# Every sixteenth dot of the expert gather is handed from VectorE to GpSimd and ScalarE

### What does this kernel compute?

```python
def peer_ffn(h, w_pq, peer_keys, peer_u, peer_v):
    ...                                    # scores of the keys, top 16 pairs per head: idx, gate
    def one_block(args):                   # 128 tokens
        x_blk, i_blk, g_blk = args
        u = jnp.take(peer_u, i_blk, axis=0)
        a = jax.nn.gelu(jnp.einsum("td,thkd->thk", x_blk, u)) * g_blk
        v = jnp.take(peer_v, i_blk, axis=0)
        return jnp.einsum("thk,thkd->td", a, v)
    return lax.map(one_block, (hb, ib, gb)).reshape(B, S, D)
```

### What does the change do?

Sixteen of the 256 dots (steps 10, 26, ..., 250) leave VectorE. After it has issued gather n, GpSimd waits for row m = n - 2 if m is one of the sixteen, multiplies it by `h2` in place, and ScalarE sums the products with a copy that accumulates. VectorE skips these steps; its next dot waits for the sum and frees two buffers. ScalarE takes the sums in a fixed order among its other work: four before `exponentiate(0)`, four after it, one after every second turn of the loop over the first half (which is unrolled for that), the last before `exponentiate(1)`.

```diff
+    POOLED = range(10, NH * PH * TOPK, 16)
...
                 pool.wait_ge(freed, n + 1)
                 gather_row(nc, p, n, peer_u)
+                m = n - 2
+                if m in POOLED:
+                    pool.wait_ge(landed[m % GR], m // GR * 16 + 16)
+                    row = rows[:, m % GR, :]
+                    nc.gpsimd.tensor_tensor(row, row, p.h2[:, m // PICKS, :], ALU.mult).then_inc(multiplied, 1)
...
-                    dve.wait_ge(landed[n % GR], n // GR * 16 + 16)
-                    if n:
-                        dve.wait_ge(freed, n + GR - 1)
-                    nc.vector.tensor_tensor_reduce(out=junk[:, n % 2, :], in0=rows[:, n % GR, :], in1=p.h2[:, u // PH, :],
-                                                   scale=1.0, scalar=0.0, op0=ALU.mult, op1=ALU.add,
-                                                   accum_out=weight[:, n:n + 1]).then_inc(freed, 1)
+                    if n not in POOLED:
+                        dve.wait_ge(landed[n % GR], n // GR * 16 + 16)
+                        if n:
+                            dve.wait_ge(freed, n + GR - 1 - (n - 2 in POOLED))
+                        if n - 1 in POOLED:
+                            dve.wait_ge(summed_up, POOLED.index(n - 1) + 1)
+                        nc.vector.tensor_tensor_reduce(out=junk[:, n % 2, :], in0=rows[:, n % GR, :], in1=p.h2[:, u // PH, :],
+                                                       scale=1.0, scalar=0.0, op0=ALU.mult, op1=ALU.add,
+                                                       accum_out=weight[:, n:n + 1]).then_inc(freed, 1 + (n - 1 in POOLED))
...
+            def sum_products(first, end):
+                for j in range(first, end):
+                    n = POOLED[j]
+                    act.wait_ge(multiplied, j + 1)
+                    row = rows[:, n % GR, :]
+                    nc.scalar.activation(row, row, ACT.Copy, accum_out=weight[:, n:n + 1]).then_inc(summed_up, 1)
...
+            sum_products(0, 4)
             exponentiate(0)
+            sum_products(4, 8)
             copy_keys(0)
...
-            with act.Fori(0, P // 8 - 1) as g:
+            for g in range(P // 8 - 1):
                 for bank in range(2):
                     read_out(g, 0, bank)
                     hot_by_scalar(g * 16 + 8 * (bank + 3), 0, g * 8, 8 + 4 * bank, both)
+                if g % 2 == 1:
+                    sum_products(8 + g // 2, 9 + g // 2)
             for bank in range(2):
                 read_out(P // 8 - 1, 0, bank)
 
+            sum_products(15, 16)
             exponentiate(1)
```

More of the change, by code:

```diff
@@ L2068, in peer_stage @@
          iota_in, sums_in, x_back, gain_in, added, sums, mean_ready, rooted, normed, stored, final, piece_used,
-         pieces_indexed, slab_used) = core.new(
+         pieces_indexed, slab_used, multiplied, summed_up) = core.new(
             "dve_done", "rows_used", "shifted", "exponentiated", "gelued", "weighted", "picks_turned",
@@ L2072, in peer_stage @@
             "sums_in", "x_back", "gain_in", "x_added", "x_sums", "mean_ready", "rooted", "normed",
-            "stored", "final_steps", "pieces_used", "pieces_indexed", "expert_slabs_used")
+            "stored", "final_steps", "pieces_used", "pieces_indexed", "expert_slabs_used",
+            "rows_multiplied", "products_summed")
         cols_hot = core.new("cols_hot_low", "cols_hot_high")
```

### Where does the old version spend its time?

The page is one execution under the profiler, slowest core; times in us unless marked ns, Lnnn a source line. Parts: engine busy times, 40 slices in busy tenths (PEclk is TensorE's granted clock), DMA queues, the critical chain, the costliest instruction groups (busy, mean ns, idle before and its releaser), DMA issues. The chain is left out here.

```text
span 3233.2 us, 30451 instructions
## 1 busy us (share of the span) xinstructions
PE 2442.6 (76%) x10473; PEld 1867.0 (58%) x10473; DVE 2188.2 (68%) x3036; ACT 1107.1 (34%) x1880; POOL 823.7 (25%) x571
## 2 busy tenths in 40 slices
PE   6896999999999999999999996000034005999994
PEld 5765787888888887888778796000023004444441
DVE  3698546545454555564545558999999999565668
ACT  4434235344343445454555442000089105000000
POOL 0200000000010100000000002777766773644444
PEclk9998599999999999999999998555555558999997
DMA  8452065565656555655435564999999996999998
GB/s 241 156 169 91 7 203 176 189 195 183 193 184 194 181 195 173 201 172 176 153 122 183 175 213 185 420 397 386 393 394 394 389 404 217 376 409 410 409 409 344
DMA packets 277587, 813.19 MB, mean 252 GB/s; under 512 B 32601, under 2 KB 40001, under 8 KB 243424
## 3 DMA queue, kind: packets, MB, share of 16 engines
q1 hardware_dynamic: 203504, 408.87, 37.9%
q0 software_dynamic: 73728, 402.69, 31.4%
q10 hardware_dynamic: 240, 0.18, 0.0%
HBM read 807.48 MB, written 4.19 MB: 251 GB/s over the span
## 5 line engine op out<-in xcount | busy, mean ns | idle before, releaser
L194 DVE TENSOR_TENSOR wl<-ring,wh 128x1024 fp32r<-128x1024 f32 (+2 forms) x616 | 738.9, 1241 | 647.1 <-ACT wh L189 644.5
L189 ACT CAST wh<-ring 128x1024 fp32r<-128x1024 f32 (+2 forms) x616 | 609.7, 1040 | 702.7 <-PE ps L210 649.1
L208 PE MATMUL ps<-wh,th 128*128 128x512 f32 (+1 forms) x1632 | 641.5, 393 | 28.8 <-DVE wl L194 21.6
L1805 POOL DMA_INDIRECT expert_rows<-in_peer_u,index x256 | 481.7, 1882 | 626.7 <-PE ps L1891 437.8
L210 PE MATMUL ps<-wh,tl 128*128 128x512 f32 (+1 forms) x1632 | 634.4, 389 | 0.0
L209 PE MATMUL ps<-wl,th 128*128 128x512 f32 (+1 forms) x1632 | 634.3, 389 | 0.0
L2195 DVE CUSTOM_DVE_ANT_0 junk<-expert_rows,h 128x2048 f32<-128x2048 f32 x256 | 570.1, 2287 | 6.0 <-DMA expert_rows<-in_peer_u,index 5.1
L2218 DVE SCALAR_TENSOR_TENSOR x_and_pieces<-expert_pieces,const,x_and_pieces 128x1024 f32<-128x1024 f32 x256 | 327.8, 1283 | 170.1 <-DMA expert_pieces<-in_peer_v,piece_index 87.2
L2278 PE MATMUL ps<-expert_slabs,by_expert 128*128 128x512 f32 x1024 | 439.7, 592 | 0.7 <-ACT by_expert L2319 0.7
L208 PEld LDWEIGHTS ps<-wh,th 128*128 128x128 f32 x1632 | 308.0, 189 | 101.8 <-DVE wl L194 31.8
L210 PEld LDWEIGHTS ps<-wh,tl 128*128 128x128 f32 x1632 | 307.7, 189 | 63.6
(11 more groups left out here) (332 smaller groups left out, 2748.5 us busy)
## 6 DMA issues: line engine op xcount, KB each, us to landing
ring<-in_w_in SPq DMA_DIRECT2D x112, 1024.0 KB, 5.1
ring<-in_w_up SPq DMA_DIRECT2D x64, 1024.0 KB, 5.3
ring<-in_w_down SPq DMA_DIRECT2D x64, 1024.0 KB, 5.0
expert_slabs<-in_peer_v SPq DMA_DIRECT2D x128, 512.0 KB, 6.8
ring<-in_w_out SPq DMA_DIRECT2D x32, 1024.0 KB, 5.0
ring<-in_w_peer_q SPq DMA_DIRECT2D x16, 1024.0 KB, 5.2
ring<-in_w_ukv SPq DMA_DIRECT2D x8, 1024.0 KB, 5.3
ring<-in_w_uq SPq DMA_DIRECT2D x8, 768.0 KB, 4.6
```

The costliest lines, as they stand in the source:

```text
L189: self.nc.scalar.copy(self.wh[:, i % 2, two, 0:w], self.ring[:, i, two, 0:w]).then_inc(self.high_ready, 1)
L194: self.nc.vector.tensor_tensor(self.wl[:, i % 2, two, 0:w], self.ring[:, i, two, 0:w], self.wh[:, i % 2, two, 0:w].bitcast(F32), ALU.subtr ...
L208: mm(o, hi, wh, start=start and k == 0, stop=False)
L1805: nc.gpsimd.indirect_dma_start(p.rows[:, n % GR, :], None, peer_u, bass.IndirectOffsetOnAxis(ap=p.index[:, n:n + 1], axis=0)).then_inc(p.l ...
```

### How long did it take before?

| what | value |
| --- | --- |
| device time, median of 3 | 3234.27 us |
| the profiled execution: its span | 3233.2 us |
| VectorE busy over the span | 2188.2 us (68%) |
| GpSimd busy over the span | 823.7 us (25%) |
| the dots of u, first and last start | 1998.4 and 2675.4 us |
| VectorE busy from 2200 to 2300 us | 98.93 of 100 us |
| ScalarE busy from 2300 to 2400 and from 2400 to 2500 us | 46.73 and 98.16 of 100 us |
| GpSimd busy from 2200 to 2300 us | 69.55 of 100 us |
| DMA rate from 2200 to 2300 and from 2800 to 2900 us | 391 and 409 GB/s |
| a gather of u, from issue to landing: least, median, most | 5.8, 9.9, 15.3 us |

### Faster or slower?

The kernel now needs 2.2% more time.

| kernel | device time, median us (lowest to highest) | against before |
| --- | --- | --- |
| before, same chip | 3233.89 (3233.25 to 3235.56) | |
| with the change | 3303.97 (3303.34 to 3308.54) | ratio 1.0218, 95% interval 1.0203 to 1.0232 |

The change makes the kernel 70 us slower. The profiled execution after has a span of 3301.5 us. Its dots run from 1997.7 to 2746.1 us, where those before ran from 1998.4 to 2675.4 us: the last dot starts 70.7 us later, so the whole loss arises in the stretch of the dots.

The account below looks back on a forecast made before the run. The prediction took VectorE to bound the stretch of the dots: 29 us more for the 16 moved dots plus 5 us near the end, +34 us, gave 3268 us, range 3245 to 3295.

Parts of the forecast that it names:

- the side: Whether the changed kernel ends slower or faster: slower was given 0.84, faster 0.11, within 0.2% 0.05.
- 16 dots are 35 us of VectorE's work: In the stretch of the dots: removing 16 dots at 2.22 us each takes 35 us from VectorE.
- multiply and dot take turns: GpSimd's multiply and VectorE's dot, each with two SBUF inputs, do not overlap; the next dot stands still 3.4 to 4.2 us.
- four squares of 512 elements: Estimate of a 2048-element GpSimd multiply from squares seen in the trace, 0.85 to 1.04 us each, 3.4 to 4.2 us.
- the forecast's 4 us for each multiply: Each dot moved to GpSimd gives 2.2 us and costs about 4 us: 16 x 1.8 = 29 us more.
- the sums on ScalarE are beside the path: In the stretch of the dots: ScalarE's sums were taken not to delay VectorE, with no time added for them.
- 5 us near the end: After step 246, VectorE's `share(1)` needs `exponentiate(1)`, now behind the sum of row 250: 5 us allowed.
- the forecast's own sum: 29 us for the 16 moved dots and 5 us near the end: +34 us.
- The forecast's other side: If multiply and dot overlap freely, 35 us come off less 5 us, ending at 3204 us; a faster kernel was given 0.11.
- held-back gathers: GpSimd's wait for rows to land could hold back the gathers and add up to 25 us more.
- Multiplies that met the picking parts: Multiplies falling into VectorE's picking parts instead of beside dots would cost less, up to 15 us in all.

### Why was the prediction right about the side and too small by half?

The main cause of the measured 70 us: each of the 16 multiplies on GpSimd takes 4.5 us, twice the 2.2 us of the dot that it replaces, and VectorE stands still for most of it, either held in the middle of its own work or waiting for the sum that comes late. With the multiply cut to 16 of its 2048 elements, and all waits and sums left in, the kernel took 3239.5 us instead of 3304.0: 65 of the 70 us, 4.0 us for each multiply. Even then the kernel was 5 us slower than before, since VectorE waited 36.6 us more than before, against the 35.4 us of the removed dots.

- That 16 dots are 35 us of VectorE's work was right: the dots start 2.215 us apart. But no run took these 35 us off the kernel's time.
- That multiply and dot take turns was right. After the change six dots beside a multiply last 6.57 us instead of 2.29, 4.29 us longer. When GpSimd filled the rows with zeros for about as long, without reading, no dot took over 2.30 us; when the dots read their second input from PSUM, none took over 2.29 us, and the kernel came down by 35 us to 3268.7. The Trainium skill, "SBUF — State Buffer", section "Who interferes with whom", says that a VectorE instruction with two SBUF inputs contends with a GpSimd instruction that reads SBUF, not with one that only writes it; both runs agree. That this run ends where the forecast stood, at 3268 us, means nothing: it has other holds and waits than the forecast added up.
- The multiply was taken at 3.4 to 4.2 us, about four squares of 512 elements; it takes 4.49 us where nothing holds it. The Trainium skill, "GPSIMD Engine Reference", section "3.1 Elementwise — side-by-side cycle accounting", gives 4497 ns for a two-input addition of 2048 float32 elements; the 4492 ns of this trace agrees. As a cost to the kernel, the forecast's 4 us for each multiply met the 65 us that were measured, but in part by luck: only 44 us show as instructions that grew, not 16 x 4.3 = 69, and the other 20 us are waits that the length of the multiply made longer (57.0 us in place of 36.6).
- The step that failed is "the sums on ScalarE are beside the path": the forecast priced the handover at nothing, but for 5 us near the end. The dot behind a handed-over row waits for a chain of three engines: the row lands, GpSimd waits for a dot and multiplies, ScalarE sums for 1.9 us. VectorE's added waits came to 57.0 us, and to 36.6 us where the multiply was cut short: 17.6 us for sums, 12.8 us for `share(1)` (VectorE's scaling of the second half's expert weights) and 6.2 us for rows. With these 36.6 us in place of the 5, the forecast's own sum gives 66 us instead of 34.
- The longest wait of a dot for a sum is 15.4 us, for that of row 138: ScalarE was inside its loop until 2409.4 us, while the multiply had ended at 2400.6. The wait was 15.4 us too with the multiply cut to 16 elements, and 6.6 us with the loop's sums one turn earlier: it comes from the sum's place in ScalarE's order, not from the length of the multiply.
- The forecast's other side, 3204 us if multiply and dot overlap freely, has the same gap: with next to no multiply left to overlap, the kernel took 3239.5 us.
- The chain holds VectorE up without the hold too. With fills, which hold no dot, the waits for the sum rose to 50.9 us, and the kernel still took 3281.3 us. Hence of the 65 us some 42 come with the time that GpSimd takes (6 of them as holds of short instructions) and 23 with its reads; the split is that of these runs, since a dot that isn't held waits instead.
- The 5 us allowed for `share(1)` were 15.9 us: it comes behind step 246 but waits for the landing, multiply and sum of row 250. With its exponentials put ahead of that sum on ScalarE and the loop's sums one turn earlier, the wait was gone, but the kernel took 3297.0 us, only 7 us less, since waits for the last sum and for rows took its place.
- The held-back gathers were allowed up to 25 us beyond the predicted time. With the multiply two gathers later, GpSimd's waits for rows fell from 97 to 7 us and the kernel to 3286.0 us, 18 us less although the holds grew by 11 us: this belongs into the forecast itself, not its margin.
- Multiplies that met the picking parts were to cost less, up to 15 us in all. They were hardly cheaper: six short instructions there were held for 18.5 us, three of them by 4.3 us each, as the dots were.

It stays open how the waits and holds would share the time in an order in which no dot comes near the sum: it wasn't tried to move VectorE's wait behind several more dots. Nor does a run show that all 35 us could come off. The 256 gathers (268 MB) took 683 us before, from the first issue at 1992.4 us to the last dot, which is 393 GB/s; by an estimate from these numbers 35 us less would ask 414 GB/s. The kernel before moved 391 GB/s from 2200 to 2300 us, 409 GB/s behind the dots (2800 to 2900 us), and 420 GB/s only from 2060 to 2120 us.

### What carries over to other kernels?

Work that is taken off a bounding engine has not left its path if that engine soon waits for the result: price the whole chain (arrival, the slower engine's time, the next engine, its place in that engine's order) and compare it with the work that the bounding engine has in hand meanwhile. Before work is given to a helper that also feeds the transfers, see what stands behind it in its queue, and for a pair of engines that take turns, count the helper's time in full against the bounding engine. Moving an input to PSUM is a cheap test for such turns: in the kernel before, it left the time at 3234.5 us. Such a test can change more than the hold: here it also shortened the issue of the gathers.

### What did the runs show of the hardware?

- The issue of an indirect gather on GpSimd took 1.91 us in the median beside dots with both inputs in SBUF and 0.93 us beside dots with one in PSUM (1.17 us at most of 256), at no difference in the kernel's time (3234.5 against 3234.3 us): the issue had slack before the change.
- Moving the second input of a 128x2048 dot to PSUM left the dot's time as it was, 2.283 against 2.287 us.
- Zero fills of 128x2048 on GpSimd (1.81 us each), in place of the multiply, also held a few short instructions of the picking parts (mainly conversions and one-input operations on 128x16 and 128x32 elements), by 6.2 us in all, while no dot was held.
